# Forgetting attention in a two-layer encoder step: probabilities formed by a second set of scores with keys on the partitions

## What was changed

The scores are computed twice. The first time the queries are on the partitions, as before, and only the row maximum is taken from them (`row_scores`, `fox_max`). TensorE spreads the negated maxima, ScalarE copies them as a row into the stack `q2`, and the second set of scores (`key_scores`) has the keys on the partitions, up to 512 queries along the free axis, and the maximum already subtracted. ScalarE writes the exponential to SBUF without a sum and copies its high part; the low part is taken from SBUF by VectorE or GpSimd, by the number of the piece. The transposes go. The columns 64 to 127 of the value stack are ones, so that the products give the row sums on the other 64 partitions, and VectorE takes the reciprocal of a 64 x 512 block and multiplies. A head has 12 pieces; products follow the scores by four pieces (`LAG`), the exponentials lie in a ring of four, and the maxima of head n+1 are taken while head n runs. There are three sets of stacks instead of two, and transfers (DMA) fill two of a set's parts that ScalarE and GpSimd copied before. Heads are unrolled, where two pairs ran in a loop. `p` counts pieces, `n` heads, `J` the half of the queries.

```diff
+LO_POOL = (1, 3, 5, 8, 10)
+LO_DVE = tuple(p for p in range(12) if p not in LO_POOL)
+LAG = 4
+RING = 4
...
+        HP = 12
+        def a_piece(a):
+
+            i = 7 - a // 2 if a < 8 else 11 - a
+            w = (i + 1) * 64 if a < 8 else (i + 1) * P
+            return i, (a % 2 if a < 8 else 0), w, a >= 8 or a % 2 == 1
+
+        def c_piece(p):
+
+            J, kb = (1, p) if p < 8 else (0, p - 8)
+            q0 = max(512 * J, kb * P)
+            return J, kb, q0, 512 * J + 512 - q0
+
...
+        def a_at(n, p):
+
+            if n == 7:
+                return []
+            if n == 0:
+                return [2 * p - 12, 2 * p - 11] if p >= 6 else []
+            return [p]
...
+                def load_set(n):
+
+                    j, t, h, r, other = parts(n)
+                    per, k = set_uses(n)
+                    sp.wait_ge(sm("fq_own"), l * 16 + 2 * n + 2)
+                    row = fd[n:n + 1, :, :].rearrange("h s n -> (h s) n")
+                    done = sm(f"fset_in{j}")
+                    sp.dma_start(k2[j][64:66, :].bitcast(F32), row).then_inc(done, 16)
+                    sp.dma_start(q2[j][66:68, :].bitcast(F32), row).then_inc(done, 16)
+                    sp.dma_start(q2[j][0:64, :].bitcast(F32), q1[j][r, :].bitcast(F32)).then_inc(done, 16)
+                    sp.dma_start(k1[j][other, :].bitcast(F32), k1[j][r, :].bitcast(F32)).then_inc(done, 16)
...
+                def pt_lo(n, p):
+
+                    g = n * HP + p
+                    N = c_piece(p)[3]
+                    pool.wait_ge(sm("ft_hi"), l * FL + g + 1)
+                    pool.tensor_tensor(ptl[g % RING][:, 0:N], pt[g % RING][:, 0:N], pth[g % RING][:, 0:N].bitcast(F32),
+                                       ALU.subtract).then_inc(sm("ft_lp"), 1)
...
+                pool.memset(fvh[:, :, 64:128].bitcast(F32), 1.0)
                 pool.memset(fvl[:, :, 64:128].bitcast(F32), 0.0).then_inc(sm("fz_ok"), 1)
...
-                def fox_expo(t, e, first=False):
-                    pr = l * 4 + t
-                    i = FOX_ORDER[e % 8]
-                    n, nb = (i + 1) * P, (1 if i < 4 else 2)
-                    s4 = st[:, e % 4, :]
-                    act.wait_ge(sm("fs_nm"), pr * 16 + e + 1)
-
-                    before = sum(NBT[:max(0, e - 1)]) if e >= 2 or first else (BT[15] - NFT, -1)[e]
-                    act.wait_ge(sm("ft_mm"), pr * NFT + before)
-                    act.activation(pbuf[e % 2][:, 0:n].rearrange("p (c n) -> p c n", c=nb),
-                                   ps[:, 2 * (e % 2):2 * (e % 2) + nb, 0:n // nb], ACT.Exp,
-                                   bias=s4[:, 0:1], accum_out=sums[:, e // 8, i:i + 1]).then_inc(sm("fs_exp"), 1)
...
+                def max_row(n, J):
+
+                    act.wait_ge(sm("fsp_mm"), (l * NH_F + n) * 2 + 2 - J)
+                    copy(q2[n % 3][96:97, 512 * J:512 * J + 512], ps[0:1, 5, :]).then_inc(sm("fm_row"), 1)
...
+                def fox_exp(n, p):
+
+                    g = n * HP + p
+                    N = c_piece(p)[3]
+                    act.wait_ge(sm("fc_mm"), l * FL + g + 1)
+                    if g >= RING:
+                        name, v = lows(l, g - RING)
+                        act.wait_ge(sm(name), v)
+                    else:
+                        act.wait_ge(sm("st_mm"), (l + 1) * 16)
+                    act.activation(pt[g % RING][:, 0:N], ps[:, 2 + g % 3, 0:N], ACT.Exp).then_inc(sm("fs_exp"), 1)
+
+                def fox_hi(n, p):
+
+                    g = n * HP + p
+                    N = c_piece(p)[3]
+                    act.wait_ge(sm("fs_exp"), l * FL + g + 1)
+                    if g >= RING:
+                        act.wait_ge(sm("pv_mm"), l * FL + g - RING + 1)
+                    else:
+                        act.wait_ge(sm("so_mm"), (l + 1) * 16)
+                    copy(pth[g % RING][:, 0:N], pt[g % RING][:, 0:N]).then_inc(sm("ft_hi"), 1)
...
+                def fox_max(n, a):
+
+                    i, c, w, end = a_piece(a)
+                    out = nmp[:, n % 2, i - 4, c:c + 1] if a < 8 else nmx[:, n % 2, i:i + 1]
+                    dve.wait_ge(sm("fa_mm"), l * FL + n * HP + a + 1)
+                    dve.tensor_reduce(out, ps[:, a % 2, 0:w], AX.X, ALU.max, negate=True).then_inc(sm("fs_nm"), 1)
+                    if a == 7:
+                        dve.wait_ge(sm("fs_nm"), l * 13 * NH_F + maxes(n, 7))
+                        dve.tensor_tensor(nmx[:, n % 2, 4:8], nmp[:, n % 2, :, 0], nmp[:, n % 2, :, 1], ALU.min).then_inc(sm("fs_nm"), 1)
...
+                def o_norm(n, J):
+
+                    j, t, h, r, other = parts(n)
+                    i = 2 * n + 1 - J
+                    out = qf[r, t, 512 * J:512 * J + 512]
+                    dve.wait_ge(sm("pv_mm"), l * FL + n * HP + (8 if J else 12))
+                    dve.reciprocal(out, ps[other, 6 + i % 2, :]).then_inc(sm("fo_norm"), 1)
+                    dve.wait_ge(sm("fo_norm"), 2 * (l * 2 * NH_F + i) + 1)
+                    dve.tensor_tensor(out, ps[r, 6 + i % 2, :], out, ALU.mult).then_inc(sm("fo_norm"), 1)
...
+                fox_v_lo(0)
+                for n in range(NH_F + 1):
+                    for p in range(HP if n < NH_F else 5):
+                        if n < NH_F:
+                            for a_ in a_at(n, p):
+                                fox_max(n + 1, a_)
+                        if n < NH_F and p and p - 1 in LO_DVE:
+                            pt_lo_(n, p - 1)
+                        elif n and p == 0 and HP - 1 in LO_DVE:
+                            pt_lo_(n - 1, HP - 1)
+                        if n and p in (0, 4):
+                            o_norm(n - 1, 1 - p // 4)
...
+                def row_scores(n, a):
+
+                    j = n % 3
+                    i, c, w, end = a_piece(a)
...
+                    if n or a >= 2:
+                        pe.wait_ge(sm("fs_nm"), l * 13 * NH_F + (maxes(n, a - 2) if a >= 2 else maxes(n - 1, 10 + a)))
+                    else:
+                        pe.wait_ge(sm("s_exp"), l * 16 + 15)
                     qb = slice(i * P, (i + 1) * P)
+                    kc = slice(c * w, c * w + w)
+                    out = ps[:, a % 2, 0:w]
+                    pe.matmul(out, q1[j][:, qb], k1[j][:, kc], start=True, stop=False)
+                    ins = pe.matmul(out, q2[j][0:68, qb], k2[j][0:68, kc], start=False, stop=not end)
+                    if end:
+                        ins = pe.matmul(ps[:, a % 2, w - P:w], identb, causb, start=False, stop=True)
+                    ins.then_inc(sm("fa_mm"), 1)
+
+                def spread(n, J):
+
+                    i = 2 * n + 1 - J
+                    pe.wait_ge(sm("fs_nm"), l * 13 * NH_F + 13 * n + (9 if J else 13))
+                    pe.wait_ge(sm("fm_row"), l * 2 * NH_F + i)
+                    if J and n >= 1:
+                        pe.wait_ge(sm("ada_ev"), NADA * l + min(n + 3, NADA))
+                    for x in range(4):
+                        ins = pe.matmul(ps[0:64, 5, x * P:(x + 1) * P], nmx[:, n % 2, 4 * J + x:4 * J + x + 1].broadcast_to([P, 64]), ident[:, :],
+                                        start=True, stop=True, skip_group_check=True)
+                    ins.then_inc(sm("fsp_mm"), 1)
...
-                def p_transposes(t, e, first):
-                    pr = l * 4 + t
-                    i = FOX_ORDER[e % 8]
-                    pe.wait_ge(sm("fs_exp"), pr * 16 + e + 1)
-                    for bb in range(NBT[e]):
-                        g = BT[e] + bb
-                        pe.wait_ge(sm("ft_lo"), pr * NFT + (max(0, g - 1) if first else g - 1))
-                        k0, k1_ = 4 * bb, min(4 * bb + 4, i + 1)
-                        for kb in range(k0, k1_):
-                            ins = pe.transpose(ps[:, 4 + g % 2, (kb - k0) * P:(kb - k0 + 1) * P], pbuf[e % 2][:, kb * P:(kb + 1) * P], ident[:, :])
-                        ins.then_inc(sm("ft_mm"), 1)
...
+                def key_scores(n, p):
+
+                    j, g = n % 3, n * HP + p
+                    J, kb, q0, N = c_piece(p)
+                    if p in (0, 8):
+                        pe.wait_ge(sm("fm_row"), (l * NH_F + n) * 2 + 1 + p // 8)
+                    if g >= 3:
+                        pe.wait_ge(sm("fs_exp"), l * FL + g - 2)
+                    kc = slice(kb * P, (kb + 1) * P)
+                    bank = 2 + g % 3
+                    diag = q0 == kb * P
+                    pe.matmul(ps[:, bank, 0:N], k1[j][:, kc], q1[j][:, q0:q0 + N], start=True, stop=False)
+                    ins = pe.matmul(ps[:, bank, 0:N], k2[j][:, kc], q2[j][:, q0:q0 + N], start=False, stop=not diag)
+                    if diag:
+                        ins = pe.matmul(ps[:, bank, 0:P], causb, identb, start=False, stop=True)
+                    ins.then_inc(sm("fc_mm"), 1)
...
+                def products(n, p):
+
+                    h, g = n % 2, n * HP + p
```

(259 more changed lines are left out.)

307 lines of the change are left out of this document (55 added, 252 removed).

## What the kernel has to compute

```python
SEQ, HEAD_DIM, FOX_HEADS, FOX_QBLK, DEPTH = 1024, 64, 8, 128, 2
def fox_prompt(q, k, v, logf):
    F = jnp.cumsum(logf, axis=1)
    ...
    def block(args):                     # one block of 128 queries
        qi, Fi, i = args
        s = jnp.einsum('bqhd,bkhd->bhqk', qi, k).astype(jnp.float32) * SCALE
        s = s + Fi[..., None] - Fk[:, :, None, :]
        qpos = i * FOX_QBLK + jnp.arange(FOX_QBLK)
        s = jnp.where(kpos[None, :] <= qpos[:, None], s, -jnp.inf)
        p = jax.nn.softmax(s, axis=-1)
        return jnp.einsum('bhqk,bkhd->bqhd', p.astype(v.dtype), v)
```

## Baseline

| | us |
|---|---|
| median of 3 runs | 2948.57 |
| lowest and highest | 2943.88, 2949.45 |
| the profiled execution's own time | 2950.99 |
| its span in the trace | 2949.2 |

### Its profile

How to read it: one execution, slowest core, us unless ns; L and a number is a source line. 1 busy time by engine, 2 the same in 40 slices (tenths; PEclk the granted TensorE clock), 3 DMA queues, 4 the chain that set the end, 5 groups by cost and what they waited for, 6 DMA issues and landing times. The chain is left out here.

```text
span 2949.2 us, 47650 instructions
## 1 busy us (share of the span) xinstructions
PE 2795.4 (95%) x19305; PEld 2655.9 (90%) x19305; DVE 1330.0 (45%) x2421; ACT 983.9 (33%) x1994; POOL 132.8 (5%) x104
## 2 busy tenths in 40 slices
PE   6999888899999999999999997889999999999997
PEld 5999777798999999999979986778989999999997
DVE  3236766616433333333461477665173333333335
ACT  4215755625222112211242266555251122111222
POOL 0000011101000000000010001111010000000000
PEclk8999999999999999999999999999999999999999
DMA  8200032132211111111323002221221111111121
GB/s 301 72 33 32 30 116 87 55 110 77 81 58 43 57 57 57 48 66 57 113 70 102 22 13 87 87 75 58 88 88 58 44 43 57 43 43 43 43 86 61
DMA packets 139500, 203.25 MB, mean 69 GB/s; under 512 B 8416, under 2 KB 94480, under 8 KB 138832
## 3 DMA queue, kind: packets, MB, share of 16 engines
q1 hardware_dynamic: 139360, 201.27, 19.9%
HBM read 170.45 MB, written 31.00 MB: 68 GB/s over the span
## 5 line engine op out<-in xcount | busy, mean ns | idle before, releaser
L1680 PE MATMUL ps<-hh,wh 128*128 128x352 f32 x2112 | 696.1, 330 | 14.8 <-DVE wl L1168 11.0
L1682 PE MATMUL ps<-hh,wl 128*128 128x352 f32 x2112 | 685.2, 324 | 0.0
L1681 PE MATMUL ps<-hl,wh 128*128 128x352 f32 x2112 | 683.5, 324 | 0.0
L1680 PE MATMUL ps<-uh,wh 128*128 128x352 f32 x1536 | 500.2, 326 | 4.1 <-DVE modn L1632 2.6
L1681 PE MATMUL ps<-ul,wh 128*128 128x352 f32 x1536 | 493.0, 321 | 0.0
L1682 PE MATMUL ps<-uh,wl 128*128 128x352 f32 x1536 | 493.0, 321 | 0.0
L1680 PEld LDWEIGHTS ps<-hh,wh 128*128 128x128 f32 x2112 | 401.4, 190 | 20.9 <-DVE wl L1168 11.0
L1681 PEld LDWEIGHTS ps<-hl,wh 128*128 128x128 f32 x2112 | 402.5, 191 | 1.3
L1682 PEld LDWEIGHTS ps<-hh,wl 128*128 128x128 f32 x2112 | 401.6, 190 | 0.0
L640 ACT ACTIVATE wh<-raw 128x2048 fp32r<-128x2048 f32 (+1 forms) x86 | 164.3, 1911 | 580.0 <-PE ps L2101 579.0
L1645 DVE TENSOR_TENSOR y<-ps,y 128x352 f32<-128x352 f32 x336 | 173.1, 523 | 351.5 <-PE ps L1682 351.2
(11 more groups left out here) (286 smaller groups left out, 4093.9 us busy)
## 6 DMA issues: line engine op xcount, KB each, us to landing
ada_v<-w_ada SPq DMA_DIRECT2D x32, 1024.0 KB, 6.3
raw<-w_up SPq DMA_DIRECT2D x32, 1024.0 KB, 5.3
raw<-w_down SPq DMA_DIRECT2D x32, 1024.0 KB, 5.0
raw<-w_in SPq DMA_DIRECT2D x12, 1024.0 KB, 6.9
x_kept<-xr SPq DMA_DIRECT2D x6, 1408.0 KB, 9.4
xf<-x_kept SPq DMA_DIRECT2D x2, 4224.0 KB, 13.3
x_kept<-xf SPq DMA_DIRECT2D x6, 1408.0 KB, 5.8
xr<-x_kept SPq DMA_DIRECT2D x2, 4224.0 KB, 13.6
```

The costliest lines, as they stand in the source:

```text
L1680: pe.matmul(out, w_hi, m_hi, start=start and k == 0, stop=False)
L1681: pe.matmul(out, w_hi, m_lo, start=False, stop=False)
L1682: return pe.matmul(out, w_lo, m_hi, start=False, stop=stop and k == nk - 1)
```

## Forecast, written ahead of the run

With the loop gone, VectorE was taken to bound the stage: 20.4 us a head, 23 with waits; eight heads plus about 6 us give 190 against 203, 13 us a layer, 26 in all, stated as 2918 us, range 2868 to 2962.

## Measured

Run time went up by 1.3%.

| | before | after |
|---|---|---|
| median of 4 runs each, side by side, us | 2948.35 | 2987.21 |
| lowest and highest, us | 2943.88, 2949.45 | 2986.02, 2987.90 |
| ratio, 95% interval | | 1.0134 (1.0117 to 1.0152) |
| profiled execution's own time, span, us | 2950.99, 2949.2 | 2987.90, 2986.1 |

The change makes the kernel 39 us (1.3%) slower. All of it lies in the stage: from the first scores of forgetting attention to the first matmul of the output projection the trace of before has 215.1 and 213.1 us (372.73 to 587.81, 1821.84 to 2034.92), that of after 233.4 and 234.8 us (372.27 to 605.66, 1835.78 to 2070.57), 40.0 us more in sum.

The account below looks back on a forecast made before the run.

Parts of the forecast that it names:

- a loop of maximum, exponential, transpose and splits: Forgetting attention before the change: claimed to bound the stage at 25.4 us a head, with no engine filling it.
- The reciprocal's price: New normalization on VectorE: 3 us taken per reciprocal of 512 columns, between 0.69 and up to 4.0 us.
- VectorE's sum: VectorE's work per head after the change: 10,624 columns, 14.4 us, plus two reciprocals, 20.4 us in all.
- the stage is then set by its busiest engine: Forgetting attention after the change: with the loop gone, VectorE, taken as busiest, sets the pace at 20.4 us a head.
- 2.6 us a head added for waits: Allowance for waits around the reciprocals and GpSimd's traffic, taking a head from 20.4 to 23 us.
- TensorE's sum: TensorE's work per head, hardly changed: transposes gone save 4.3 us, second scores add 4.3 us.
- about 6 us of filling and draining: Ends of the forgetting attention stage: about 6 us added to eight heads, giving 190 us a layer.
- the 203 us with which the forecast was compared: Stage before, first transpose of the exponentials to output projection: 203.4 and 203.0 us in the two layers.
- The other side of the prediction: Reciprocals of 4 us stop VectorE twice a head, delaying maxima TensorE needs: about 2980 us; no separate chance given.
- the 27 us a head: Head time in forgetting attention if reciprocals of 4 us hold up the maxima that TensorE waits for.
- The 2865 us forecast for cheap reciprocals: If reciprocals run at the maximum's rate, a head costs near 19 us, the kernel about 2865 us; no separate chance given.

## Review

### Why the prediction was wrong

The main cause of the measured outcome is the normalization: 32 reciprocals of 64 x 512 on VectorE, 3.36 us each. With a copy in their place (0.69 us) the kernel took 2930.3 us, 0.9947 of before, where the change took 2987.2 us, 1.0134 of before. They turn a gain of 16 us into a loss of 39. In the first layer the eight heads then took 171.5 us instead of 197.5, and TensorE waited 0.4 us for the maxima instead of 15.1.

Point by point:

- The prediction held that a loop of maximum, exponential, transpose and splits bound the stage before, and that the change takes this loop away. The runs fit that: with the copy TensorE is busy 22.1 of 22.6 us of a middle head, where a head took 24.6 us before (196.6 us for eight). No run tests the loop of the kernel before by itself.
- The reciprocal's price was nearly right: 3 us taken, 3.36 us measured. From 128 to 512 columns a reciprocal grows from 0.952 to 3.355 us, 6.3 ns a column, where the maximum grows from 0.292 to 0.692 us, 1.0 ns. The Trainium skill, page "VectorE: DVE Perf Modes", section "First, the fixed hardware budget", says that a reciprocal runs as an iterated division; the six times longer column here agrees with that.
- VectorE's sum was short: 20.4 us a head forecast, 22.2 us busy in the mean of the five middle heads (21.6 to 22.4). The two reciprocals make up 0.7 us of the difference, and three low parts of 128 x 512, which took 1.01 instead of 0.69 us, 1.0 us. The mean over all eight heads, 161.15/8 = 20.1 us, comes near the forecast by luck, since the last head has no maxima to take and its own normalization falls in the drain.
- The step that failed first: "the stage is then set by its busiest engine", which was taken to be VectorE, with only 2.6 us a head added for waits. TensorE's sum was called hardly changed and not set beside VectorE's, though the 174 us that the prediction read for it are 21.7 us a head, more than 20.4. With the copy it is 22.1 us a head at the full granted clock. Two engines with 22 us of work each in one head, bound to each other by two PSUM banks for the maxima, did not run at the larger of the two: middle heads took 24.8 to 27.4 us instead of 23. That both count is shown from both sides: 34 us less of TensorE's work (half of the second scores left out) gave 18 us, and 64 us less of VectorE's maxima gave 22 us.
- Missing from the sum was the clock. TensorE stops for up to 2.1 us behind a reciprocal, and in the heads the granted clock was 0.95, as against 1.00 with the copy. Of the 26 us that the heads of the first layer lose to the reciprocals, 13 are TensorE's idle time and 13 the longer busy time of the same matmuls; an estimate from the granted clock, 0.05 of 197.5 us, puts 10 of these down to the clock. The change did not bring the lower clock: in the kernel before it was 0.93, so the full clock is a part of what the copy gains.
- The second step that failed: "about 6 us of filling and draining". In the first layer the drain alone took 14.0 us, some 3 of them the last products and 8.2 two reciprocals and two multiplications in a row. With the copy it still took 10.8 us (566.9 to 577.67), because the result goes through VectorE, ScalarE and GpSimd in turn after the last products, and ScalarE splits a weight for 1.91 us in between. The filling took 21.9 us against 13.9; a part of that is not lost but moved, as the first head's maxima are in it and the last head has none.
- The sum, put beside the first layer: 184 us forecast for the heads and 197.5 measured, 6 us for filling and draining and 14.0 for the drain alone. The filling, 8.0 us longer, lies ahead of the 203 us with which the forecast was compared, and these 203 us reach 2.2 us into the output projection. Also, 26 us off 2948 give 2922 us, not the 2918 of the forecast.
- The other side of the prediction, that the maxima stand behind the reciprocals and the time comes to about 2980 us, comes near the measured time and has half the mechanism. TensorE does wait there. But the 27 us a head that it took, from reciprocals of 4 us, are those of the longest heads only; the mean is 24.7 us, and the longer drain and filling make up the rest, so the time is in part luck. And cutting each reciprocal in two changed nothing (ratio 1.0118 of before, as against 1.0134), so it is not the length of one instruction alone. That it is VectorE's time as a sum fits the gain from the shorter maxima, but these also answer TensorE sooner, and no run tells the two apart.
- The 2865 us forecast for cheap reciprocals were too low as well: with the copy it was 2930 us. TensorE's 22.1 us a head is the larger part of that floor, since half of the second scores left out on top gave 2911 us.

Open: cutting the reciprocals in four made the kernel 34 us slower than the change. VectorE has 14 us more to do, by the fixed costs of the pieces. In the first layer TensorE's wait of 15.1 us for the maxima went, and waits of 13.0 us for the next modulation's columns, which stand behind the pieces, and of 10.6 us for the multiplication, which now ends later, came; how these add up was not tried further.

### What to carry to other kernels

Sum the work of every engine in the new stage before calling one of them the limit: here two at 22 us each in a slot of 25 us held each other up, and each microsecond saved on either gave back only a third to two thirds. Price an operation at the width at which it will run; a reciprocal over a replicated block cost by its columns here, 3.36 us on 64 x 512, where the kernel before took one on 128 x 8 in 0.19 us and paid 0.69 us for copying the spread values. The time at the end of a stage, when the last piece runs alone through several engines, is a term of its own.

### What the runs showed of the hardware

VectorE and GpSimd slowed each other on SBUF tiles. Low parts of 128 x 512 taken from SBUF had a mean of 1.011 us in the heads, where the same operation with an operand in PSUM had 0.69 us before. Single ones show it: VectorE's timeline of the kernel after,

```profile
454.05 0.69 DVE L1538 TENSOR_TENSOR ptl<-pt,pth 128x512 fp32r<-128x512 f32 x1 [0.70 <-ACT pth L714]
...
488.08 1.50 DVE L1538 TENSOR_TENSOR ptl<-pt,pth 128x512 fp32r<-128x512 f32 x1
```

and GpSimd's, with nothing running at 454 and this from 487.67 to 489.03:

```profile
487.67 1.36 POOL L628 TENSOR_TENSOR ptl<-pt,pth 128x384 fp32r<-128x384 f32 x1 [1.54 <-ACT pth L714]
```

VectorE's instruction ends half a microsecond behind GpSimd's, as if it had been held for most of that time. The other way round, a low part of GpSimd took 1.28 us beside a reciprocal of VectorE, which reads PSUM, and 1.72 us when it started 0.12 us behind a low part of VectorE, which took its 0.69 us at 461.31:

```profile
458.71 1.28 POOL L635 TENSOR_TENSOR hl<-qf,hh 128x512 fp32r<-128x512 f32 x1
...
461.43 1.72 POOL L635 TENSOR_TENSOR hl<-qf,hh 128x512 fp32r<-128x512 f32 x1
```

That reciprocal took its 3.35 us (from 456.61) with GpSimd busy beside it from 457.47 on. So five low parts of twelve given to GpSimd do not relieve VectorE by their full time. No run here moved them back.
